# Two norms of a transformer kernel applied after the up-projection in place of before it

**Profiler page.** How to read it: one execution, slowest core, us unless ns; L and a number is a source line. 1 busy time by engine, 2 the same in 40 slices (tenths; PEclk the granted TensorE clock), 3 DMA queues, 4 the chain that set the end, 5 groups by cost and what they waited for, 6 DMA issues and landing times.

```text
span 2893.2 us, 32330 instructions
## 1 busy us (share of the span) xinstructions
PE 2744.3 (95%) x13194; PEld 2226.0 (77%) x13194; DVE 1397.3 (48%) x2121; ACT 1076.8 (37%) x1656; POOL 210.8 (7%) x187
## 2 busy tenths in 40 slices
PE   4999899999899999999998999989999979999998
PEld 3887788888776666788887888878877758788887
DVE  7687577763454553655435333244425344433332
ACT  3576422222455553423324233232224442423222
POOL 1000100001013332000010000000001000100000
PEclk9999999999999999999999999989999979999999
DMA  7433255563310001232331323322222203232331
GB/s 264 139 117 103 68 168 179 176 206 113 105 44 15 15 15 51 73 101 89 102 101 60 102 89 103 93 80 95 95 88 83 71 22 103 80 102 89 99 101 55
DMA packets 78548, 278.88 MB, mean 96 GB/s; under 512 B 8560, under 2 KB 10928, under 8 KB 78144
## 3 DMA queue, kind: packets, MB, share of 16 engines
q1 hardware_dynamic: 78400, 276.82, 29.6%
HBM read 274.69 MB, written 2.10 MB: 96 GB/s over the span
## 4 chain that ended last, share of the span: by engine, by line
PE 88%; DVE 6%; ACT 4%; issue 1%; DMA 1%; DVEq 0%; ACTq 0%; SPq 0%
PE bank L497 25%; PE bank L498 24%; PE bank L499 24%; PE bank L882 2%; PE bank L863 1%; PE bank L560 1%; PE bank L561 1%; PE bank L562 1%; DVE h_lo_f L1635 1%; PE bank L845 1%; DVE ada_acc L1568 1%; DVE w_lo L1545 1%; DVE nsa_probs L2009 1%; PE bank L453 1%; PE bank L687 1%
## 5 line engine op out<-in xcount | busy, mean ns | idle before, releaser
L497 PE MATMUL bank<-h_hi,w_hi 128*128 128x512 f32 (+1 forms) x2256 | 879.6, 390 | 35.4 <-DVE h_lo L1645 24.8
L498 PE MATMUL bank<-h_lo,w_hi 128*128 128x512 f32 (+1 forms) x2256 | 869.1, 385 | 0.0
L499 PE MATMUL bank<-h_hi,w_lo 128*128 128x512 f32 (+1 forms) x2256 | 869.0, 385 | 0.0
L1545 DVE TENSOR_TENSOR w_lo<-raw,w_hi 128x1024 fp32r<-128x1024 f32 (+2 forms) x430 | 526.3, 1238 | 525.3 <-ACT w_hi L1028 525.1
L1028 ACT ACTIVATE w_hi<-raw 128x1024 fp32r<-128x1024 f32 (+2 forms) x430 | 435.0, 1032 | 405.2 <-PE bank L499 352.3
L497 PEld LDWEIGHTS bank<-h_hi,w_hi 128*128 128x128 f32 x2256 | 429.9, 191 | 124.0 <-DVE h_lo L1645 27.8
L499 PEld LDWEIGHTS bank<-h_hi,w_lo 128*128 128x128 f32 x2256 | 429.7, 190 | 84.5
L498 PEld LDWEIGHTS bank<-h_lo,w_hi 128*128 128x128 f32 x2256 | 430.3, 191 | 81.5 <-issue 0.2
L497 PE MATMUL bank<-mid_hi,w_hi 128*128 128x512 f32 (+1 forms) x792 | 294.1, 371 | 0.0
L498 PE MATMUL bank<-mid_lo,w_hi 128*128 128x512 f32 (+1 forms) x792 | 293.1, 370 | 0.0
L499 PE MATMUL bank<-mid_hi,w_lo 128*128 128x512 f32 (+1 forms) x792 | 293.1, 370 | 0.0
(11 more groups left out here) (318 smaller groups left out, 3089.0 us busy)
## 6 DMA issues: line engine op xcount, KB each, us to landing
raw<-in_ada SPq DMA_DIRECT2D x96, 512.0 KB, 4.6
raw<-in_up SPq DMA_DIRECT2D x88, 512.0 KB, 3.6
raw<-in_bup SPq DMA_DIRECT2D x88, 512.0 KB, 3.6
raw<-in_down SPq DMA_DIRECT2D x32, 512.0 KB, 4.1
raw<-in_bdown SPq DMA_DIRECT2D x32, 512.0 KB, 3.6
raw<-in_b_conv SPq DMA_DIRECT2D x24, 512.0 KB, 3.4
raw<-in_down SPq DMA_DIRECT2D x16, 384.0 KB, 3.3
raw<-in_bdown SPq DMA_DIRECT2D x16, 384.0 KB, 3.1
```

Of the source, the lines that this page charges most:

```text
L497: e.matmul(out[:, tokens], hi[:, ws], x_hi, start=first and i == 0, stop=False)
L498: e.matmul(out[:, tokens], hi[:, ws], x_lo, start=False, stop=False)
L499: m = e.matmul(out[:, tokens], lo[:, ws], x_hi, start=False, stop=last and i == nk - 1)
L1545: e.tensor_tensor(w_lo[q % SPLIT_SLOTS][:, 0:n], raw[slot][:, 0:n], hi.bitcast(F32), ALU.subtract).then_inc(weights_lo.up(q), 1)
```

**Timings so far.**

| what | before |
|---|---|
| median of 3 runs | 2894.74 us |
| the profiled execution's own time | 2894.9 us |
| span of its trace | 2893.2 us |
| TensorE matmul busy | 2744.3 us (95%) |
| VectorE, ScalarE, GpSimd busy | 1397.3, 1076.8, 210.8 us |
| chain that ended last, TensorE's share | 88% |
| VectorE and ScalarE busy of the 120 us from 1580 to 1700 (up-projection behind norm 4; TensorE busy 120.00) | 41.47 and 34.73 us |
| TensorE's waits for h_lo, 1534 to 1580 and 2505 to 2530 | 13.0 and 4.1 us |
| lowest granted clock of a 5 us stretch there (1 is 2.4 GHz) | 0.62 and 0.78 |
| from the residual of tile 6 to that of tile 7 (counted from 1), ahead of norms 4 and 6 | 15.40 and 5.60 us |
| one matmul of a mean over half of the tokens, in the chain | 0.43 us |
| a table load of ScalarE | 1.28 us |

**Task.**

```
D_MODEL = 1024
SEQ = 512
EPS = 1e-6
FFN_RES_WEIGHT = 0.5
D_FF = 2816

def rmsnorm_2(x, g):
    xf = x.astype(jnp.float32)
    y = xf * lax.rsqrt(jnp.mean(xf * xf, axis=-1, keepdims=True) + EPS)
    return (y * g.astype(jnp.float32)).astype(x.dtype)

def swiglu(x, w_gu, w_down):
    g, u = jnp.split(x @ w_gu, 2, axis=-1)
    return (jax.nn.silu(g) * u) @ w_down

def second_block(x, ...):
    for l in range(DEPTH_2):
        x = x + FFN_RES_WEIGHT * swiglu(rmsnorm_2(x, norm_ffn1_g[l]), ffn1_w_gu[l], ffn1_w_down[l])
        x = x + hybrid_mixer(rmsnorm_2(x, norm_mix_g[l]), ...)
        x = x + FFN_RES_WEIGHT * swiglu(rmsnorm_2(x, norm_ffn2_g[l]), ffn2_w_gu[l], ffn2_w_down[l])
    return rmsnorm_2(x, final_norm_g)
```

**Change tried.** For norms 4 and 6 the products of the up-projection take x times the norm's weight (times the final norm's weight too, at norm 4), split into h_hi and h_lo as soon as each tile of x is complete. All 8 output tiles of the stage ahead are made whole. The means are made after the fourth of the eight steps of the first pair of products, over all 512 tokens at once, and the factor of a token goes to a buffer of its own, `late_rstd`. VectorE multiplies the gate's bank by it ahead of the Silu (which before read the bank itself) and the Silu's result by it again, in place of the bank of the up half. At norm 4 x itself is normed by `first_normed` in the first 8 pairs. Squares and their sums get buffers that no longer lie in h_hi.

```diff
          ("norm_ffn1", 1, 1, False), ("b_norm_ffn1", None, 0, True), ("b_norm_mix", None, 0, False),
          ("b_norm_ffn2", None, 0, False), ("b_final_norm", None, 0, False))
 LAST_NORM = 7
+
+LATE = (4, 6)
 class Mark:
...
         mid_lo = at("mid_lo", 44 * KB, [P, FT, T], F32R)
         act_sb = [at(f"act{i}", (88 + 2 * i) * KB, [P, T]) for i in range(3)]
         first_rstd = at("first_rstd", 94 * KB, [P, T])
+
+        late_rstd = at("late_rstd", 98 * KB, [P, T])[:, :]
+        late_sum = at("late_sum", 96 * KB, [P, T])[:, :]
+        late_slots = ((ada_acc[0][:, :], ada_acc[1][:, :]), (act_sb[0][:, :], act_sb[1][:, :]))
+        late_sums = (late_sum, act_sb[2][:, :])
...
                     multiply(outs, qs, HALVES[1], rows(h_hi, h_lo), h_made(norm, 1), 0, KT, True, True, names)
                     filled.also("h_read", norm)
                 else:
-                    multiply(outs, qs, FULL, rows(h_hi, h_lo), h_made(norm, 1), 0, KT, True, True, names)
+                    between = None
+                    if late_norm[0] is not None:
+                        late_norm[0] = None
+                        between = (4, lambda: means(norm, 2))
+                    multiply(outs, qs, FULL, rows(h_hi, h_lo), h_made(norm, 1), 0, KT, True, True, names, between)
                     filled.also("h_read", norm)
                 if folds:
                     fold()
...
                 def unit(n, *chunks):
                     return take(*((s.name, (n, k0) if n_chunks > 1 else (n,)) for k0, nk in chunks))
-                for n in range(begin, KT - 1):
+                full = KT if s.norm in LATE else KT - 1
+                for n in range(begin, full):
                     out = open_bank(G, s.name, n)
                     for k0, nk in s.chunks:
                         q, = unit(n, (k0, nk))
                         whole = k0 + nk == end
                         multiply([out], [q], FULL, src, ready, k0, nk, k0 == 0, whole, [(s.name, n) if whole else ("part", q)])
                         fold()
+                if s.norm in LATE:
+                    late_norm[0] = s.norm
+                    return
                 n = KT - 1
                 outs = [open_bank(G, s.name, n, half) for half in range(2)]
                 for k0, nk in s.chunks[:-2]:
...
                 w.wait_ge(*constants("ones"))
                 e.activation(table_probe, ones[:, 0:1], f)
+            def gained(norm, k):
+                w.wait_ge(*norm_vec("value", norm, k))
+                e.activation(h_hi[:, k, :], hl32[:, k, :], ACT.Copy).then_inc(norm_act.up("hi", norm, k), 1)
+
             def add_to_x(s):
-                for n in range(KT - 1):
+                for n in range(KT if s.norm in LATE else KT - 1):
                     for _ in s.chunks:
                         take()
                     square(s.norm, n, 0, FULL)
                     if s.weight is not None:
                         square(s.norm, n, 0, FULL, s.weight)
+                    if s.norm in LATE:
+                        gained(s.norm, n)
+                if s.norm in LATE:
+                    late_norm[0] = s.norm
+                    return
                 for _ in s.chunks[:-2]:
                     take()
                 take(len(s.chunks[-2:]))
...
                         finish_norm(2)
                     else:
                         take(2)
+                    if late_norm[0] is not None:
+                        late_norm[0] = None
+                        inverse_rms(norm, 2)
                     s = act_sb[j % 3][:, :]
-                    if conv is not None:
-                        w.wait_ge(*ffn_vec("conv", f, j))
-                        e.activation(s, s, ACT.Silu).then_inc(ffn_act.up("silu", f, j), 1)
-                    else:
-                        w.wait_ge(*filled(up, j))
-                        if j >= 3:
-                            w.wait_ge(*ffn_vec("mid", f, j - 3))
-                        e.activation(s, bank(up, j), ACT.Silu).then_inc(ffn_act.up("silu", f, j), 1)
-                        emptied[up, j] = ffn_act("silu", f, j)
+                    w.wait_ge(*ffn_vec("scaled" if conv is None else "conv", f, j))
+                    e.activation(s, s, ACT.Silu).then_inc(ffn_act.up("silu", f, j), 1)
                     w.wait_ge(*ffn_vec("product", f, j))
                     e.activation(mid_hi[:, j, :], s, ACT.Copy).then_inc(ffn_act.up("mid", f, j), 1)
                 load_table(ACT.Ln)
...
                 norm_tiles(norm, range(6, KT), 0, g)
                 norm_tiles(norm, range(KT), 1, g, during=(3, 5), limit=walk.taken - n + 4)
+            def gained(norm, k):
+
+                v, hi = hl32[:, k, :], h_hi[:, k, :].bitcast(F32)
+                w.wait_ge(*norm_vec("x", norm, k, 1))
+                w.wait_ge(*filled("h_read", norm - 1))
+                g = col(NORMS[norm][0], k)
+                if NORMS[norm][3]:
+                    e.tensor_scalar(v, x[:, k, :], col("final_norm", k), g, ALU.mult, ALU.mult).then_inc(norm_vec.up("value", norm, k), 1)
+                else:
+                    e.tensor_scalar(v, x[:, k, :], g, None, ALU.mult).then_inc(norm_vec.up("value", norm, k), 1)
+                w.wait_ge(*norm_act("hi", norm, k))
+                e.tensor_tensor(h_lo[:, k, :], v, hi, ALU.subtract).then_inc(norm_vec.up("h", norm, k, 1), 1)
+
+            def late_factor(norm):
+
+                if NORMS[norm][3]:
+                    variance(norm, 2)
+                    w.wait_ge(*norm_act("rstd", norm, 2))
+                    e.tensor_tensor(late_rstd, late_rstd, first_rstd[:, :], ALU.mult).then_inc(norm_vec.up("factor", norm), 1)
+                    w.wait_ge(*norm_vec("factor", norm))
+                else:
+                    w.wait_ge(*norm_act("rstd", norm, 2))
+
+            def first_normed(norm, k):
+                e.scalar_tensor_tensor(out=x[:, k, :], in0=x[:, k, :], scalar=col("final_norm", k), in1=first_rstd[:, :],
+                                       op0=ALU.mult, op1=ALU.mult).then_inc(norm_vec.up("x2", norm, k, 1), 1)
+
             def add_to_x(s):
-                for n in range(KT - 1):
+                for n in range(KT if s.norm in LATE else KT - 1):
                     for _ in s.chunks:
                         take()
                         fold()
                     residual(s, n, None, FULL)
+                    if s.norm in LATE:
+                        gained(s.norm, n)
+                if s.norm in LATE:
+                    late_norm[0] = s.norm
+                    return
                 for _ in s.chunks[:-2]:
                     take()
                     fold()
...
                             w.wait_ge(*ffn_vec("mid", f, j - 3))
                         causal_conv(ffn_vec, (f, j), "conv", s, bank(up, j), [col(wn, 22 * i + j) for i in range(3)], col(bn, j))
                         emptied[up, j] = ffn_vec("conv", f, j)
+                    else:
+                        if late_norm[0] is not None:
+                            late_norm[0] = None
+                            late_factor(norm)
+                        w.wait_ge(*filled(up, j))
+                        if j >= 3:
+                            w.wait_ge(*ffn_act("mid", f, j - 3))
+                            w.wait_ge(*ffn_vec("mid", f, j - 3))
+                        e.tensor_tensor(s, bank(up, j), late_rstd, ALU.mult).then_inc(ffn_vec.up("scaled", f, j), 1)
+                        emptied[up, j] = ffn_vec("scaled", f, j)
+                        if NORMS[norm][3] and j < KT:
+                            first_normed(norm, j)
+                        w.wait_ge(*ffn_act("silu", f, j))
+                        e.tensor_tensor(s, s, late_rstd, ALU.mult).then_inc(ffn_vec.up("rescaled", f, j), 1)
+                        w.wait_ge(*ffn_vec("rescaled", f, j))
                     w.wait_ge(*ffn_act("silu", f, j))
                     w.wait_ge(*filled(up, FT + j))
                     e.tensor_tensor(s, s, bank(up, FT + j), ALU.mult).then_inc(ffn_vec.up("product", f, j), 1)
...
```

More of the change, by code:

```diff
@@ L273, in build, with square_places @@
         rstd = hl32[:, 7, :]
+        def square_places(norm, which):
+            if norm in LATE:
+                return late_slots[which], late_sums[which]
+            return square_slots[which], square_sums[which]
         hg_act, hg_vec, hg_pool = mark("hg_act"), mark("hg_vec"), mark("hg_pool")
@@ L436, in tensor_program @@
             rest, mod_ring = [None], [S]
+            late_norm = [None]
             def open_bank(ring, *key):
@@ L509, in mean_of_squares @@
                 w.wait_ge(*constants("ones"))
-                e.matmul(out, mean_d[:, :], square_sums[which][:, tokens], start=True, stop=False)
-                w.wait_ge(*norm_act("square", norm, KT - 1, which, half))
-                e.matmul(out, mean_d[:, :], square_slots[which][(KT - 1) % 2][:, tokens], start=False,
+                slots, ssum = square_places(norm, which)
```

(21 more changed lines are left out.)

**After the run.** Faster: a run takes 0.85% less time than it did.

| | before | after |
|---|---|---|
| median of 4 executions | 2894.50 us (2894.11 to 2896.77) | 2872.26 us (2867.73 to 2873.04) |
| span of the profiled execution | 2893.2 us | 2871.3 us |

The ratio is 0.9915, with a 95% interval of 0.9902 to 0.9927: the kernel is faster by 0.73% to 0.98%.

The account below looks back on a forecast made before the run. TensorE, busy 95% of the span, was taken to bound the kernel; removing 19.2 and 7.7 us lost at the two norms gave 2894.7 - 26.9 = 2867.8 us, with a small rest 2869 us, between 2865 and 2877.

Parts of the forecast that it names:

- sum of lost time: At the norms ahead of both feed-forward layers: 19.2 and 7.7 us lost to waits for h_lo and the low clock behind them.
- the step: First norm: third pair's weights come 13 to 14 us after the means, TensorE has some 17 us of work, no wait.
- the sum: Whole kernel: 2894.7 us less the 26.9 us lost at the two norms gives 2867.8 us.
- strongest way to a slower kernel: Steady pairs: the longer chain overruns 10.88 us by about a microsecond, 44 us more, about 2912 us; slower: chance 0.04.
- small rest: Whole kernel: unspecified allowance that takes the forecast from 2867.8 us to 2869 us.

**Why the prediction was right.**

**The main cause.** TensorE no longer waits for the norm ahead of either feed-forward layer. A residual is here VectorE's addition of a finished output tile to x. From the seventh residual ahead of the norm to the first residual of the down-projection behind it the traces show 292.77 us before and 273.68 us after at the first of the two norms (norm 4, the double one), and 269.73 and 262.12 us at the second (norm 6, the single one): 26.70 us less. Before, TensorE waited 13.0 and 4.1 us there for h_lo, the low part of the products' input, and the granted clock fell to 0.62 and 0.78; after, it has no wait and a granted clock of 1.00. The forecast counted 26.9 us (19.2 and 7.7) as what passed there beyond the matmuls themselves, so its sum of lost time held to within 0.2 us. With the first of the two norms put back alone the kernel took 2889.84 us against 2895.92 us before, its stretch was back at 292.79 us, and that of the second kept its 262.12 us.

**Why the wait is gone: two things, of unequal weight.** The forecast named both: the products' input is made without the factor, tile by tile ahead of the norm, and the factor's own chain runs beside the first two pairs of products (a pair is 128 columns of gate and of up, 10.88 us of matmuls). With all of the change kept but TensorE made to wait for the factor first, the kernel took 2887.99 us, and 18.33 of the 26.70 us came back: 11.50 us at the double norm, 6.83 us at the single one. Running the factor's chain beside products is thus worth about two thirds. The other 8.4 us are left by subtraction; no run takes them alone. Nearly all of them (19.09 - 11.50 = 7.6 us) lie at the double norm. They fit the elementwise work on h that no longer stands behind the factor, but the change also ends the work in halves of the tokens: before, matmuls of 256 columns start 0.119 us apart (2517.22 to 2519.37 us), so two take 0.239 us where one of 512 takes 0.227 us. Over the 48 of the first pair that is an estimated 0.6 us at each norm, most of the 0.8 us left at the single one. At the single norm the waits put back were only 0.6 and 2.9 us, yet 6.83 us were lost: the clock behind them fell to 0.50 (1.2 GHz).

**The factor comes in time.** The forecast gave some 13 to 14 us from the means to the weights of the third pair, against 17 us of matmuls. The timeline of ScalarE and VectorE after the change shows the chain at the double norm; of ScalarE (start, length, line, operation, idle before and releaser):

```profile
1546.15 0.69 ACT L1088 ACTIVATE first_rstd<-bank,cols 128x512 f32<-128x512 f32 x1 [5.40 <-PE bank L528]
1546.86 1.28 ACT L1091 ACT_TABLE_LOAD   x1
1548.15 0.63 ACT L1091 ACTIVATE first_rstd<-first_rstd 128x512 f32<-128x512 f32 x1
1548.80 1.28 ACT L1095 ACT_TABLE_LOAD   x1
1550.27 0.72 ACT L1095 ACTIVATE late_rstd<-late_rstd,cols 128x512 f32<-128x512 f32 x1 [0.18 <-DVE late_rstd L1647]
1551.01 1.28 ACT L1097 ACT_TABLE_LOAD   x1
1552.30 0.63 ACT L1097 ACTIVATE late_rstd<-late_rstd 128x512 f32<-128x512 f32 x1
```

VectorE takes the factor to the first bank at 1553.69 us, 7.5 us after the first logarithm began, and the low parts of the third pair's weights are made from 1558.21 to 1560.57 us:

```profile
1558.21 2.36 DVE L1575 TENSOR_TENSOR w_lo<-raw,w_hi 128x1024 fp32r<-128x1024 f32 x2 [0.33 <-ACT w_hi L1052]
```

That is 14.4 us after the means, and the gate's bank of the second pair was filled only after it (VectorE read it at 1561.84 us). TensorE came to the third pair at 1562.32 us without a wait:

```profile
1562.32 0.39 PE L512 MATMUL bank<-h_hi,w_hi 128*128 128x512 f32 x1
```

So the products that could run without the factor lasted 16.2 us from the means, not 17, and the chain 14.4 us, not 13 to 14: the step held, but with 1.8 us to spare in place of the 3 to 4 us that the forecast's figures leave. With 2.9 us more work of VectorE ahead of those weights the double norm's stretch took 274.33 us, 0.65 us longer. The three table loads of the chain stand between logarithm and exponential and back. The Trainium skill, ScalarE: Activation LUTs, section "Table sets: the hidden batching unit", has one load for a logarithm and an exponential in a row, since one set holds both; this trace does not agree, it shows a load of 1.28 us at each change. Off TensorE's path they cost nothing now.

**The longer chain of a pair costs nothing.** The forecast set 8.2 us of work against 10.88 us of matmuls in a pair and so left the two new VectorE products out of the sum. The work measured 7.1 us, 1.1 us less than forecast. The timeline of VectorE in a pair after the change:

```profile
1572.71 0.69 DVE L1794 TENSOR_TENSOR act<-bank,late_rstd 128x512 f32<-128x512 f32 x1 [4.00 <-PE bank L514]
...
1576.22 0.69 DVE L1806 TENSOR_TENSOR mid_lo<-act,mid_hi 128x512 fp32r<-128x512 f32 x1 [0.70 <-ACT mid_hi L1170]
1577.24 2.36 DVE L1575 TENSOR_TENSOR w_lo<-raw,w_hi 128x1024 fp32r<-128x1024 f32 x2 [0.33 <-ACT w_hi L1052]
1583.60 0.69 DVE L1794 TENSOR_TENSOR act<-bank,late_rstd 128x512 f32<-128x512 f32 x1 [4.00 <-PE bank L514]
```

From the filled bank to the second split weight pass 7.1 us (0.2 us ahead of 1572.71 to 1579.60), and VectorE then waits 4.00 us for TensorE. Four more products of 0.7 us in each pair left the time at 2872.18 us; eight more made it 2949.13 us, with a pair at 12.6 us. So the strongest way to a slower kernel that the forecast named, an overrun of a pair by a microsecond, exists, but starts more than 2.9 us further on, at an estimated 4 us.

**What the sum did not hold.** The sum was 2867.8 us and the point 2869 us; the median is 2872.26 us, the fastest execution 2867.73 us. The forecast's small rest of 1.2 us had no row behind it. The trace, of the slowest of the four executions, is 4.8 us short of the 26.70 us, in stretches whose work the change hardly touches: 3.2 us ahead of the double norm and 1.6 us between the layers. The change does not make the 3.2 us: the kernel that waits for the factor has the same program up to there and took 1518.41 us to the seventh residual, against 1518.62 us before and 1521.84 us after the change. Part of them lies in the attention stage. From its last residual before (732.58 us) to its first after (1134.73 us) it took 402.2 us after the change and 400.4 us before it; with the factor waited for, 400.4 us; with four and eight more products, again the same program up to there, 405.6 us. Two stretches of 50 us that begin equally far into that stage, before and after, show TensorE busy throughout with 277 and 272 matmuls, at a granted clock of 0.97 and 0.93 (busy time and count of TensorE matmul and weight load, VectorE, ScalarE and GpSimd, then clock and DMA):

```profile
781.13:831.13 50.00, 50.00 (x277) 40.59 (x276) 17.88 (x25) 18.77 (x30) 0.00 (x0) 0.97 0.20 63
```

```profile
782.58:832.58 50.00, 50.00 (x272) 41.01 (x271) 17.45 (x24) 18.30 (x29) 0.00 (x0) 0.93 0.18 58
```

What sets the clock there from one execution to the next stays open; no run tests it.

**What to carry to other kernels.**

A factor that is constant along the contraction can leave the input of a product and be applied to the product's result: the matmuls then start on what the previous stage has just finished, and the reduction that makes the factor runs beside them until the next thing that waits for it is wanted (here the weights of the third pair). Ask two things of the profile first: whether the factor's chain (here 7.5 us, and 14.4 us to the next weights) is shorter than the products that can run without it (here 16.2 us), and whether the engine that applies it has room in every tile of the steady part (here 4 us of 10.88 us). Look at the granted clock behind a wait of TensorE too: here waits of 3.5 us at the single norm cost 6.83 us, while waits of 1.05 us in every pair of 12.6 us left the clock at 1.00.

**What the runs showed of the hardware that was not expected.**

- A wait of 2.9 us of TensorE, after one of 0.6 us and the matmuls of a mean, was followed by 4 us at a granted clock of 0.50; the stretch lost 6.83 us for 3.5 us of waits. Behind a wait of 7.59 us, at the same clock, matmuls of 512 columns started 0.43 us apart. The Trainium skill, TensorE: Matmul & The Clock Gate, section "Wait — 56ns, not 53.3ns?", gives 426.7 ns for 512 columns at the lower level; the trace agrees.
- With eight more products of VectorE in each pair, waits of 1.05 us in every pair of 12.6 us left the granted clock at 1.00 over 250 us. By the recorded waits, 48.2 us in all, they explain some two thirds of the 76.9 us that the eight more products cost; the rest does not show as idle time of TensorE, whose ends of matmuls are modelled.
- The attention stage, which the change leaves alone, took 400.3 to 405.6 us in six traces; that spread of 5.3 us stands beside the 22.2 us that the change gained in the median.
